# Regrouping the token tiles of an output projection: groups of three, three and two in place of two, three and three

### What is the reference?

```python
def _rmsnorm(x, g):
    return x * lax.rsqrt(jnp.mean(x * x, axis=-1, keepdims=True) + 1e-6) * g

merged = sigmoid(gate_mla) * o_mla + sigmoid(gate_lru) * o_lru      # [1024, 1024]
h = h + _rmsnorm(merged @ w_out, mix_post_g)                        # w_out [1024, 1024]
u = _rmsnorm(h, ffn2_pre_g)
y = (silu(u @ w_gate) * (u @ w_up)) @ w_down                        # d_ff 2816
h = h + 0.5 * _rmsnorm(y, ffn2_post_g)
```

### What does the change do?

The eight tiles are grouped as (0, 1, 2), (3, 4, 5), (6, 7). The table of banks stays: tile 2, now in the first group, takes banks 0 and 1, which the merge stage frees with its block of index 6. The beside lists follow: the steps of tiles 0 to 2 lie in the second group, those of tiles 3 to 5 in the third, and tiles 6 and 7 alone are left for after it. The turn of tile 5 moves into the third group.

```diff
-    GROUPS = ((0, 1), (2, 3, 4), (5, 6, 7))
+    GROUPS = ((0, 1, 2), (3, 4, 5), (6, 7))
     BANK = (4, 6, 0, 2, 4, 0, 2, 4)
...
 def out_steps(g, k):
-    first, count = ((0, 2), (2, 3))[g - 1]
+    first, count = ((0, 3), (3, 3))[g - 1]
     return [(s, first + i) for i in range(count) for s in range(9) if (0, 0, 1, 1, 2, 3, 3, 4, 4)[s] + i == k]
...
                 # ScalarE
-                for z in range(9):
-                    for s, q in row(z, 5, NT):
+                for z in range(8):
+                    for s, q in row(z, 6, NT):
                         entry(f2, s, q)
...
                 # GpSimd
-                for z in range(11):
-                    for s, q in row(z, 5, NT):
+                for z in range(10):
+                    for s, q in row(z, 6, NT):
                         entry(f2, s, q, False)
...
                 # VectorE
-                for z in range(9):
-                    for s, q in row(z, 5, NT):
+                for z in range(8):
+                    for s, q in row(z, 6, NT):
                         entry(f2, s, q, True)
                     if z == 3:
                         f2.lo(dve, 1, 1)
                         f2.lo(dve, 1, 2)
                     if z == 6:
                         f2.sums(dve, 0)
...
                 # TensorE
                     op.tail_of(pe, g)
-                turn(f2, 5)
                 op.evacuated(pe, 6)
                 turn(f2, 6)
                 f2.product(pe, 0, 1)
```

### What does the profiler show before the change?

How to read it: one execution, slowest core, us unless ns; L and a number is a source line. 1 busy time by engine, 2 the same in 40 slices (tenths; PEclk the granted TensorE clock), 3 DMA queues, 4 the chain that set the end, 5 groups by cost and what they waited for, 6 DMA issues and landing times.

```text
span 2285.9 us, 25908 instructions
## 1 busy us (share of the span) xinstructions
PE 2154.8 (94%) x9837; PEld 1788.0 (78%) x9837; DVE 1387.9 (61%) x1718; ACT 975.1 (43%) x1543; POOL 450.0 (20%) x453
## 2 busy tenths in 40 slices
PE   4999999999998999999999888998599999999997
PEld 3888788878886888888888777777488888888885
DVE  7668865557575656211213788677756766557666
ACT  5333333334353776311323666445433333334343
POOL 5123320000032221000012555215312321000012
PEclk8999999999999999999999999999799999999998
DMA  3345442252442221222410100455135453216334
GB/s 120 93 155 187 155 168 69 70 198 96 154 148 78 52 52 49 74 65 77 119 43 23 29 15 10 161 194 175 55 96 188 168 192 124 72 51 221 101 134 143
DMA packets 220294, 249.85 MB, mean 109 GB/s; under 512 B 24262, under 2 KB 161547, under 8 KB 220171
## 3 DMA queue, kind: packets, MB, share of 16 engines
q1 hardware_dynamic: 220170, 248.19, 33.3%
HBM read 192.06 MB, written 55.57 MB: 108 GB/s over the span
## 4 chain that ended last, share of the span: by engine, by line
PE 86%; DVE 6%; ACT 3%; POOL 3%; issue 2%; DMA 1%; POOLq 0%; SPq 0%; ACTq 0%; DVEq 0%
PE ps L88 28%; PE ps L90 28%; PE ps L89 28%; PE ps L2172 1%; PE ps L2140 1%; POOL a_rot L2057 1%; PE ps L357 1%; ACT a_probs L2116 1%; DVE a_pt L98 1%; DVE ff_t L98 1%; DVE a_s L2106 0%; DVE entry_y L342 0%; DVE w_lo L98 0%; DMA w_raw<-in_w_out_dram 0%; ACT entry_squares L282 0%
## 5 line engine op out<-in xcount | busy, mean ns | idle before, releaser
L98 DVE TENSOR_TENSOR ff_w_lo<-ff_raw,ff_w_hi 128x512 fp32r<-128x512 f32 x264 | 210.9, 802 | 171.9 <-ACT ff_w_hi L94 171.7
L88 PE MATMUL ps<-ff_t,ff_w_hi 128*128 128x512 f32 x704 | 275.5, 391 | 15.8 <-DVE ff_t L98 15.8
L89 PE MATMUL ps<-ff_t,ff_w_hi 128*128 128x512 f32 x704 | 275.1, 391 | 0.0
L90 PE MATMUL ps<-ff_t,ff_w_lo 128*128 128x512 f32 x704 | 275.1, 391 | 0.0
L94 ACT ACTIVATE ff_w_hi<-ff_raw 128x512 fp32r<-128x512 f32 x264 | 164.8, 628 | 180.4 <-PE ps L90 174.9
L88 PE MATMUL ps<-d_b_hi,d_a_hi 128*128 128x512 f32 x608 | 237.6, 391 | 3.7 <-DVE d_a_lo L98 3.7
L98 DVE TENSOR_TENSOR w_lo<-w_raw,w_hi 128x1024 fp32r<-128x1024 f32 (+2 forms) x81 | 93.6, 1160 | 237.4 <-ACT w_hi L94 237.3
L90 PE MATMUL ps<-d_b_hi,d_a_lo 128*128 128x512 f32 x608 | 236.8, 390 | 0.0
L89 PE MATMUL ps<-d_b_lo,d_a_hi 128*128 128x512 f32 x608 | 236.8, 389 | 0.0
L88 PE MATMUL ps<-ff_b,ff_w_hi 128*128 128x512 f32 x528 | 209.0, 396 | 13.5 <-issue 8.3
L89 PE MATMUL ps<-ff_b,ff_w_hi 128*128 128x512 f32 x528 | 207.8, 394 | 0.0
(11 more groups left out here) (296 smaller groups left out, 4362.4 us busy)
## 6 DMA issues: line engine op xcount, KB each, us to landing
ff_raw<-in_ffn_w_gate_dram SPq DMA_DIRECT2D x44, 512.0 KB, 3.9
ff_raw<-in_ffn_w_up_dram SPq DMA_DIRECT2D x44, 512.0 KB, 4.0
d_sums<-in_ffn_w_down_dram SPq DMA_DIRECT2D x44, 512.0 KB, 4.1
sums_scratch<-d_sums SPq DMA_DIRECT2D x88, 256.0 KB, 2.6
w_raw<-in_w_in_dram SPq DMA_DIRECT2D x32, 512.0 KB, 3.9
d_raw<-sums_scratch SPq DMA_DIRECT2D x24, 512.0 KB, 3.3
w_raw<-in_w_out_dram SPq DMA_DIRECT2D x24, 512.0 KB, 4.3
spill_scratch<-ff_st SPq DMA_DIRECT2D x44, 256.0 KB, 2.6
```

The source lines that it names most:

```text
L88: pe.matmul(out, lh, rh, start=start, stop=False, skip_group_check=go_on)
L89: pe.matmul(out, lh, rl, start=False, stop=False, skip_group_check=go_on)
L90: return pe.matmul(out, ll, rh, start=False, stop=stop, skip_group_check=go_on)
L98: return nc.vector.tensor_tensor(lo, src, as_f32(hi), ALU.subtract)
```

### What were the times without the change?

| what | value |
|---|---|
| time, median of three (range) | 2288.63 us (2288.33 to 2290.84) |
| the profiled execution: time, span | 2287.68 us, 2285.9 us |
| TensorE matmuls, busy | 2154.8 us, 94% of the span |
| VectorE busy | 1387.9 us, 61% |
| ScalarE busy | 975.1 us, 43% |
| GpSimd busy | 450.0 us, 20% |
| TensorE on the chain that ended last | 86% of the span |

### What did the forecast say?

TensorE was taken to set the pace except at the seams, with the last group becoming bound by VectorE. Terms 11 + 2 - 5 = 8 us faster gave 2280.6 us, range 2274 to 2288.

### What happened to the run time?

The edit hardly moved the run time (+0.19%).

| | median (range), 21 runs each |
|---|---|
| before | 2288.74 us (2285.69 to 2291.21) |
| after | 2292.67 us (2291.90 to 2294.76) |
| ratio after to before | 1.0019, 95% interval 1.0013 to 1.0025 |

The forecast was 2280.6 us and faster; the kernel became 3.9 us slower and lies above the stated range. The difference is small, but its interval is clear of 1.

The account below looks back on a forecast made before the run.

Parts of the forecast that it names:

- The tail: Behind the projection's last matmul: tile 6 comes first, split ahead of the weights' quadrant sums; first product some 11 us sooner.
- The third group: Last group of the projection: loses 10.7 us of matmuls, becomes bound by VectorE, takes 32 to 34 us, 3 to 5 new waits.
- The second group: Middle group of the projection: the forecast named no cost of its own for it.
- Evacuations: Waits for banks between groups: about 2 of 6.0 us back; tile 5's work can delay the last by 1 to 2 us.
- The clock: TensorE's clock behind waits: the forecast had no term for it.
- The way to the other side: Short last group: weight splits wait for tiles 3 to 5, still 41 us; costs 8 us more, 2289 us; slower 0.07.

### Why was the prediction wrong?

The main cause: 48 matmuls, 10.8 us of TensorE at 0.226 us from start to start, were moved out of the third group, where they covered part of the tiles' norm steps, into the first group, where no norm step runs beside them. The stretch up to the first matmul behind a wait for an evacuated bank, which is mostly the first group, grew by 9.3 us, from 27.1 to 36.4; that of the third group did not shrink but went from 41.4 to 42.6 us, as waits and a lower clock took the matmuls' place. The second group, with three tiles of norm steps in place of two, grew by 6.2 us, from 38.3 to 44.5. The shorter tail (the stretch from the projection's last matmul to the feed-forward's first) gave back 10.8 us. That makes 5.9 us in these stages of one trace of each kernel, and 3.9 us in the timed medians (2288.74 to 2292.67), with an interval of about 3.0 to 5.7 us; in these stages of the two traces alone the loss is thus a little larger than the medians allow, and why is open.

Point by point:

- **The tail.** Forecast: token tile 6, which the feed-forward's first product waits for, becomes the first tile of the tail and is split ahead of the weights' quadrant sums on VectorE, and the feed-forward's first product starts about 11 us sooner behind the projection's end. Right: 26.6 us became 15.8, VectorE's part of the split began at 1638.34 and the sums at 1639.48, and the wait between the last turn and the product 2.42 us in place of 8.33.
- **The third group, the step that failed.** Forecast: bound by VectorE, 32 to 34 us, hence some 8 us shorter than before, with 3 to 5 us of new waits. (The two don't quite agree: 41 us less 10.7 and plus 3 to 5 is 33 to 35.) The estimate of VectorE's work was good, 33.0 us busy, but the group took 42.6 us. TensorE waited 10.8 us in it, against 3.6 before, for three turns (a tile's transposes on TensorE, which need its second gain from VectorE) and one weight split. An amount of busy time was taken for the length of a chain that crosses the in-order queues of the engines, with 8.6 and 9.5 us from one tile's residual add to the next. The rounds had been 8.5 and 9.2 us before too, but with 18 matmuls between two turns to cover them and now with 12. That the order in the queues counts, and VectorE's load does not fill the 42.6 us, is seen in three runs. With the first norm's steps of all tiles put ahead, and the same work on every engine, the group took 38.8 us. With one tile's steps taken out of it, it took 36.1 us for the same matmuls. With the residual add moved from GpSimd to VectorE, where it takes about half as long (1.22 us for 2.35, when GpSimd is not at work beside it) but stands behind other work, it took 46.3 us, and VectorE was idle for 14 us of them.
- **The second group, a term left out.** The forecast gave it no cost of its own. It received a third tile: one turn of about 1.1 us, a wait of 2.25 us for a turn where there had been none, 6 more matmuls (1.4 us) and, behind that wait, seven matmuls 0.43 us apart and two somewhat less (granted clock of the stretch 0.92 for 0.95), about 1.7 us. That is about the 6.2 us measured.
- **Evacuations** (the copies out of PSUM, which free banks for the next group). Forecast: about 2 of 6.0 us of waits for banks come back, as the first group is longer, and the work of tile 5 can delay the last ones by 1 to 2 us, a term that its sum left out. The waits stayed, at 5.9 us. The evacuations stand on ScalarE and VectorE behind two weight splits (on VectorE 2.36 us from 1578.18, then the copies from 1580.46), and ScalarE's part of those splits waits 6.50 us for TensorE, so in these traces they follow the end of the group whatever its length.
- **The clock, a term not in the sum.** Behind some waits TensorE runs for a few us at the lower of its two levels (1.2 in place of 2.4 GHz). Behind the wait of 3.62 us at the start of the third group came first some matmuls at full pace and then seven intervals of 0.43 us from start to start, with a granted clock of 0.50. The turns behind the waits of 2.68 and 4.39 us took 1.97 us, where one in full flow took 1.04. The turn behind the wait of 2.58 us still took 1.10 us, and the slow matmuls came after it, behind the next wait of 1.11 us. Of the 42.6 us, 21.7 are matmuls at full pace, 10.8 waits and 5.0 turns; the 5.1 left are mostly this. Before, 41.4 us were 32.5 of matmuls, 3.6 of waits, 3.2 of turns and 2.1 left: the 10.8 us of matmuls that went were made up by 7.2 of waits, 1.8 of slower turns and 3.0 of the rest. The granted clock of the stretch fell from 0.96 to 0.84.

```profile
1583.04 0.63 PE L88 MATMUL ps<-w_hi,u_hi 128*128 128x512 f32 x1
1583.46 0.63 PE L89 MATMUL ps<-w_lo,u_hi 128*128 128x512 f32 x1
```

- **The way to the other side** that the forecast named, a third group that stays 41 us long, is what happened in length. Its mechanism, weight splits that wait for the chain, was the lesser part of it: TensorE waited 1.1 us for a weight split there and 9.7 us for turns. It was priced at 2289 us, since the second group's growth was missing, and a slower kernel was given a chance of 0.07.

How much of the remaining length of the third group belongs to which link is open: putting the first norm's steps of all tiles ahead took 3.8 us off it, and an add on 128 of 1024 columns 4.9 us, and it still stood at 38.8 and 37.7 us against 25 us of TensorE's own work. A later place of the turns among the matmuls, with 24 of the 96 matmuls now behind the last turn, was not tried. With the reordering in both kernels the regrouping was still slower, 2289.76 against 2285.85 us, so the rounds of that one order are not the whole of it. Two ideas fall: that bare load of VectorE filled the 42.6 us (by the reordering at equal work), and that a link moved to an engine that does it quicker must shorten the chain (by the add on VectorE).

VectorE and GpSimd also lengthen each other's steps. In the kernel after, VectorE's second gain, with two inputs in SBUF, took 3.38 us while GpSimd's add of 2.35 us ran, and 1.48 us when that add was cut to 0.46 us. The Trainium skill, in "SBUF — State Buffer", section "Who interferes with whom", says that a VectorE instruction with two SBUF inputs contends with a GpSimd instruction that reads SBUF; the trace agrees.

The add took 2.35 us on GpSimd and, alone, 1.22 us on VectorE, and the kernel was still faster with it on GpSimd, 2292.67 against 2302.13 us in their own rounds. The Trainium skill, in "PSUM — Partial Sum Buffer", section "Engine vs sequencer instructions", calls the queues of ScalarE, VectorE and GpSimd strict FIFO, and the timelines here agree: the last tile's add on VectorE began 4.8 us after its input was ready, right behind the operations listed ahead of it.

### What carries over to other kernels?

Before work is moved between groups of a pipeline, ask for each group what it hides. Matmuls that cover another engine's steps are free as long as those steps take longer; moved to a group with nothing to cover, they cost their full time. Here those of the first group cover no norm step. The length of a stretch in which several engines hand tiles to each other is read from the rounds in its timeline, from one tile's step to the same step of the next, and not from the busiest engine's sum. An operation may be cheaper on the slower engine if its place in the faster engine's queue is behind other work.

### What had not been expected of the hardware

The stretch of VectorE's work beside GpSimd was larger than expected: gains of 1.28 us became 2.29 us beside a GpSimd operation on 512 columns (1.28 us) and 3.38 us beside one on 1024 (2.35 us). It goes the other way as well: GpSimd's mean and power of a norm, on 128x1 elements, took 0.19 and 0.55 us alone and 1.28 and 1.41 us beside VectorE's gain and weight split. And a short wait can cost twice: behind one of 3.62 us seven matmuls followed 0.43 us apart in place of 0.23, with slower ones on either side, about 1.6 us more in all. It did not always: in the kernel before, a wait of 1.58 us was followed by a turn of 1.09 us and matmuls at full pace.
